# Token tile innermost in the three-pass dense products of a decoder step

## Chip, cores and metric

One NeuronCore of a Trainium2 chip runs the whole program. The metric is the device time of one execution in microseconds, and lower is better. Three executions of the kernel before gave 2957.78 us in the median.

## The reference, cut to what matters

One decoder layer is computed for 1024 new prompt tokens and 8 single sample tokens. Most of its arithmetic is in dense products with large weight matrices:

```
x = x + 0.5 * swiglu(rms_norm(x, ln_ffn1), ffn1_gate, ffn1_up, ffn1_down)     # 1024 -> 2816 -> 1024
z = rms_norm(x, ln_mix) @ w_in                                                  # 1024 -> 2848
...   # chunked gMLP gating and the RWKV-7 recurrence on z
x = x + concat(ya, yb) @ w_out
x = x + cross_attn(rms_norm(x, ln_xattn), mem_k, mem_v, xa_q, xa_o)
x = x + 0.5 * swiglu(rms_norm(x, ln_ffn2), ffn2_gate, ffn2_up, ffn2_down)
y = rms_norm(x, final_norm)
```

## The kernel before

**Layout.** Activations lie transposed, features on the 128 partitions and the 1032 tokens along the row, and the tokens are cut into three tiles t0, t1 and t2 of 344. A dense product is worked off in *units*: one unit makes 128 output features for all three token tiles, each tile in a PSUM bank of its own. Units alternate between two sets of three banks (`st` 0 uses banks 0 to 2, `st` 1 banks 3 to 5), so one set is emptied while the other is filled.

**Three passes for accuracy.** Weight and activation are each split into a high and a low float32r part, and three products are added up: low weight times high activation (line 372), high weight times low activation (line 373), high times high (line 374). The contraction over 1024 features has eight steps `k` of 128, in two *pieces* of four (`h` 0 and 1), because weights arrive in slots of four steps. So a unit has 8 x 3 x 3 = 72 matmuls of 344 columns, 36 in each piece. Where the contraction is 768 long (the `down` product of the last of three hidden groups), it has six steps, the second piece has two, and a unit has 54.

**The order within a piece** is set by `product`, which is called once for each token tile: it runs through the steps `k` and issues the three passes for each, all into that tile's bank. So a piece first does its 12 matmuls into t0's bank, then 12 into t1's, then 12 into t2's. The last matmul of a tile in piece 1 raises `mm[st]` by one, so `mm` tells of the tiles one by one; the last matmul of piece 0 raises `w_used`, which frees that weight slot.

**Around it.** SyncE loads raw weights; GpSimd splits each slot in two instructions (lines 345 and 350) as soon as `w_used` (piece 0) or `mm` of all tiles (piece 1) says that the slot is free. It does so for the unit after next. VectorE empties the banks, tile by tile, as `mm` rises: line 442 or 448 and on to 454 and 459 in the gate and up products (with ScalarE at 424 and 428 between them), line 482 in the down products, lines 532, 501 and 509 where the result also becomes the next product's split input (`residual_vector` with `split_vector`; ScalarE makes the high part at 492). There the loop handles tile c's bank first and then the split of tile c-1. Lines 585 and 1448 are plain emptying.

**Waits of TensorE.** A unit waits until the unit before last on its banks has been emptied (`evac`). A `down` product waits in its first unit, ahead of piece 0, for the first four hidden tiles, and ahead of piece 1 for all of them (`hid_lo`). `win_a` (first part of the input projection) and the first gate product of the second FFN wait in the same way for the split input (`x_lo`): half of it ahead of piece 0, all of it ahead of piece 1. After `w_out` come the transposes of the memory tokens, which wait for all banks (`mem_tensor_a`); after the input projection, the query projection and the last down product other work waits for all banks too (`prep_tensor`, `att_tensor`, `final_tensor`). The very first unit of the kernel has an order of its own, tile by tile (`tile_ready`).

Of the kernel before, what the change touches and what calls it, by code (L numbers as in the profile page):

```python
# [57 lines left out]
def program(nc, A, O):  # L58
# [4 lines left out]
    with ctx:  # L63
# [8 lines left out]
        def at(name, shape, off, dt=F):  # L72
            return nc.alloc_sbuf_tensor_at(name, shape, dt, offset=off)
# [22 lines left out]
        w_hi = at("w_hi", [P, 4, 4, P], arena_w + 8192, R)  # L96
        w_lo = at("w_lo", [P, 4, 4, P], arena_w + 16384, R)
# [6 lines left out]
        bank = [ctx.enter_context(nc.psum_tensor(f"bank{i}", [P, 512], F)) for i in range(8)]  # L104
# [115 lines left out]
        def S(name):  # L220
            if name not in sems:
                sems[name] = ctx.enter_context(nc.semaphore(name))
            return sems[name]
# [4 lines left out]
        w_used = [S(f"w_used{i}") for i in range(2)]  # L228
        mm = [S("mm0"), S("mm1")]
# [74 lines left out]
        def unit_steps(eng, ph, body, after=None):  # L304


            def run(i, s):
                for_u = ph["u0"] + s
                body(i, s, [((2 * for_u + h) % 4, (2 * for_u + h) // 4 + i) for h in (0, 1)])
                if after:  # L310
                    after(2 * i + s)
            pairs(eng, ph, lambda i: [run(i, s) for s in (0, 1)], static=after is not None)
            if ph["units"] % 2:
                i = ph["units"] // 2
                run(i, 0)

        def split_k(kt):
            return [(0, min(4, kt)), (4, kt - 4)]
# [35 lines left out]
        def multiply(pe, ph, piece_ready=None, tile_ready=None, after_first=None,  # L354
                     after=None):

            nt, width, kt = len(ph["toks"]), ph["width"], ph["kt"]

            def body(i, s, turns):
                st = (ph["u0"] + s) % 2
                pieces = list(zip((0, 1), turns, split_k(kt)))

                def product(h, slot, k0, nk, t):
                    t0, tn = ph["toks"][t]
                    out = bank[3 * st + t][0:width, 0:tn]
                    for k in range(nk):
                        a, b = w_hi[:, slot, k, 0:width], w_lo[:, slot, k, 0:width]
                        hi, lo = ph["hi"][:, k0 + k, t0:t0 + tn], ph["lo"][:, k0 + k, t0:t0 + tn]  # L370
                        first, last = k0 + k == 0, k0 + k == kt - 1
                        nc.tensor.matmul(out, b, hi, start=first, stop=False)  # L372
                        nc.tensor.matmul(out, a, lo, start=False, stop=False)  # L373
                        m = nc.tensor.matmul(out, a, hi, start=False, stop=last)  # L374
                    if h == 1:
                        m.then_inc(mm[st], 1)
                    elif t == nt - 1:
                        m.then_inc(w_used[slot // 2], 1)

                pe.wait_ge(evac[st], i * nt + ph["mm0"][st])  # L380
                if tile_ready and isinstance(i, int) and s == 0:
                    for h, (slot, turn), _ in pieces:
                        pe.wait_ge(split_done[slot], turn + 1)
                    for t in range(nt):
                        tile_ready(t)
                        for h, (slot, turn), (k0, nk) in pieces:
                            product(h, slot, k0, nk, t)
                    after_first()
                    return
                for h, (slot, turn), (k0, nk) in pieces:  # L390
                    if piece_ready and s == 0:
                        piece_ready(h)
                    pe.wait_ge(split_done[slot], turn + 1)
                    for t in range(nt):
                        product(h, slot, k0, nk, t)
                if after_first and isinstance(i, int) and s == 0:
                    after_first()
            unit_steps(pe, ph, body, after)

        def each_tile(eng, ph, fn, after=None):  # L400
# [1633 lines left out]
```

## Time and profile before

| | us |
|---|---|
| median of three runs (2954.82 to 2958.74) | 2957.78 |
| span of the profiled execution | 2956.9 |
| TensorE busy in it, matmuls | 2724.3 (92%) |
| VectorE, ScalarE, GpSimd busy | 1186.9, 527.8, 1230.9 |

The page gives the span of the profiled execution, from its first to its last instruction; it names no other time of that execution, and the span lies 0.9 us under the median. Line numbers (L372) are those of the kernel. PE is TensorE's matmul, PEld its weight load, DVE VectorE, ACT ScalarE, POOL GpSimd. A matmul's duration in the trace contains its way through the array, and matmuls overlap; what a matmul costs in a row of them is the distance from its start to the start of the next.

### The profile page before, as it was taken

To read this page: it belongs to the slowest core of one execution; us is meant where nothing else is said; L and a number is where in the kernel's file an instruction comes from. 1 tells how busy PE (TensorE), PEld (TensorE's weight loads), DVE (VectorE), ACT (ScalarE), POOL (GpSimd) and SP (SyncE) were. 2 spreads that over 40 slices of the span, in tenths; PEclk is the share of its full clock that TensorE was granted. 3 is DMA by queue.
4 is the path that set the end of the run, shared out by engine and by line. 5 is a ranking of instruction groups with operands and counts; after the bars stand their busy time and mean duration, and the time that the engine had idled before them with its cause. 6 is when DMAs were issued, how large, how long until landed. Compare 5 with 4: busy or idle time off the path is not lost.

```text
span 2956.9 us, 45589 instructions
## 1 busy us (share of the span) xinstructions
PE 2724.3 (92%) x17867; PEld 2604.0 (88%) x17867; DVE 1186.9 (40%) x2064; ACT 527.8 (18%) x1098; POOL 1230.9 (42%) x949
## 2 busy tenths in 40 slices
PE   5999999999999964988888798987999999999998
PEld 5999999999999962887876398986899999999997
DVE  6332233133614359556555553153353312331333
ACT  4110011011301012332324223012121100100112
POOL 4444444444544356423332446400444444444442
PEclk8999999999999986999998699998999999999999
DMA  3111111111321100000001214222211111111111
GB/s 108 46 46 47 47 48 47 46 46 41 109 61 44 41 31 0 1 1 1 1 1 68 97 47 121 92 86 86 91 45 46 46 48 48 47 46 46 46 38 73
DMA packets 220686, 150.24 MB, mean 51 GB/s; under 512 B 10831, under 2 KB 211113, under 8 KB 219946
## 3 DMA queue, kind: packets, MB, share of 16 engines
q1 hardware_dynamic: 217850, 135.11, 15.2%
q10 hardware_dynamic: 2256, 13.71, 1.2%
q8 instruction: 67, 1.10, 0.2%
q14 instruction: 33, 0.27, 0.0%
q0 software_dynamic: 480, 0.05, 0.0%
HBM read 134.80 MB, written 14.04 MB: 50 GB/s over the span
## 4 chain that ended last, share of the span: by engine, by line
PE 87%; DVE 7%; ACT 2%; issue 2%; DMA 0%; POOL 0%; SPq 0%; DVEq 0%; ACTq 0%; POOLq 0%
PE bank L372 24%; PE bank L374 23%; PE bank L373 23%; PE bank L1101 3%; PE bank L1107 2%; PE bank L1094 1%; PE bank L1539 1%; PE bank L1508 1%; PE bank L1572 1%; DVE TT L1014 1%; PE bank L1161 1%; PE bank L1132 1%; PE bank L1172 1%; DVE z L829 1%; PE bank L1173 0%
## 5 line engine op out<-in xcount | busy, mean ns | idle before, releaser
L345 POOL TENSOR_TENSOR w_hi<-raw,cst 128x512 fp32r<-128x512 f32 x366 | 464.2, 1268 | 1231.5 <-PE bank L374 1051.4
L372 PE MATMUL bank<-h_hi,w_lo 128*128 128x344 f32 x2856 | 915.4, 321 | 8.9 <-issue 7.5
L374 PE MATMUL bank<-h_hi,w_hi 128*128 128x344 f32 x2856 | 914.0, 320 | 0.0
L373 PE MATMUL bank<-h_lo,w_hi 128*128 128x344 f32 x2856 | 913.4, 320 | 0.0
L372 PEld LDWEIGHTS bank<-h_hi,w_lo 128*128 128x128 f32 x2856 | 536.0, 188 | 10.9 <-issue 9.2
L350 POOL TENSOR_TENSOR w_lo<-raw,w_hi 128x512 fp32r<-128x512 f32 (+1 forms) x398 | 514.1, 1292 | 64.7 <-ACT w_hi L342 35.0
L374 PEld LDWEIGHTS bank<-h_hi,w_hi 128*128 128x128 f32 x2856 | 536.7, 188 | 1.1
L373 PEld LDWEIGHTS bank<-h_lo,w_hi 128*128 128x128 f32 x2856 | 535.0, 187 | 1.4
L374 PE MATMUL bank<-hid_hi,w_hi 128*128 128x344 f32 x1056 | 337.8, 320 | 0.0
L372 PE MATMUL bank<-hid_hi,w_lo 128*128 128x344 f32 x1056 | 337.7, 320 | 0.0
L373 PE MATMUL bank<-hid_lo,w_hi 128*128 128x344 f32 x1056 | 337.6, 320 | 0.0
L482 DVE SCALAR_TENSOR_TENSOR x<-bank,x 128x344 f32 x120 | 62.0, 517 | 353.7 <-PE bank L374 353.7
L448 DVE TENSOR_TENSOR tmp<-bank,rstd 128x344 f32<-128x344 f32 x132 | 68.2, 517 | 338.2 <-PE bank L374 338.2
L374 PEld LDWEIGHTS bank<-hid_hi,w_hi 128*128 128x128 f32 x1056 | 199.0, 188 | 0.0
L372 PEld LDWEIGHTS bank<-hid_hi,w_lo 128*128 128x128 f32 x1056 | 198.7, 188 | 0.0
L373 PEld LDWEIGHTS bank<-hid_lo,w_hi 128*128 128x128 f32 x1056 | 198.3, 188 | 0.0
L424 ACT ACTIVATE gate_s<-gate_s 128x344 f32<-128x344 f32 x132 | 64.7, 492 | 729.6 <-DVE gate_s L442 729.6
L442 DVE TENSOR_TENSOR gate_s<-bank,rstd 128x344 f32<-128x344 f32 x132 | 67.8, 516 | 289.9 <-PE bank L374 289.9
L971 POOL TENSOR_TENSOR LoT<-LQ,cst 128x512 f32<-128x512 f32 x80 | 102.3, 1292 | 128.7 <-PE bank L1101 99.0
L428 ACT ACTIVATE hid_hi<-tmp 128x344 f32 (+1 forms) x132 | 64.9, 492 | 474.9 <-DVE tmp L454 474.9
L459 DVE TENSOR_TENSOR hid_lo<-tmp,hid_hi 128x344 f32 (+1 forms) x132 | 110.5, 863 | 0.0
L454 DVE TENSOR_TENSOR tmp<-tmp,gate_s 128x344 f32<-128x344 f32 x132 | 97.0, 735 | 13.8
(312 smaller groups left out, 3459.4 us busy)
## 6 DMA issues: line engine op xcount, KB each, us to landing
raw<-in_ffn_gate SPq DMA_DIRECT2D x88, 256.0 KB, 2.9
raw<-in_ffn_up SPq DMA_DIRECT2D x88, 256.0 KB, 2.9
raw<-in_ffn_down SPq DMA_DIRECT2D x80, 256.0 KB, 2.7
raw<-in_w_in SPq DMA_DIRECT2D x44, 256.0 KB, 2.8
cache<-in_cache_mem_k SPq DMA_DIRECT2D x8, 1024.0 KB, 4.9
cache<-in_cache_mem_v SPq DMA_DIRECT2D x8, 1024.0 KB, 4.9
x_save<-x ACTq DMA_DIRECT2D x1, 4128.0 KB, 12.5
x<-x_save ACTq DMA_DIRECT2D x8, 516.0 KB, 6.8
```

The source lines that it names most:

```text
L345: nc.gpsimd.tensor_tensor(w_hi[part], raw[part], cst[:, C_ONE:C_ONE + 1, 0:ph["width"]].to_broadcast([P, nk, ph["width"]]), ALU.mult)\
L350: nc.gpsimd.tensor_tensor(w_lo[part], raw[part], w_hi[part].bitcast(F), ALU.subtract).then_inc(split_done[slot], 1)
L372: nc.tensor.matmul(out, b, hi, start=first, stop=False)
L373: nc.tensor.matmul(out, a, lo, start=False, stop=False)
L374: m = nc.tensor.matmul(out, a, hi, start=False, stop=last)
L428: nc.scalar.activation(hi[:, ds(i, 1), tslice(t)], tmp[:, t:t + 1, :], ACT.Copy).then_inc(S("hid_hi"), 1)
L442: nc.vector.tensor_tensor(gate_s[:, t, :], bank[3 * sg + t][:, 0:344], rstd[:, t, :], ALU.mult).then_inc(evac[sg], 1)
L448: nc.vector.tensor_tensor(tmp[:, t, :], bank[3 * su + t][:, 0:344], rstd[:, t, :], ALU.mult).then_inc(evac[su], 1)
L454: nc.vector.tensor_tensor(tmp[:, t, :], tmp[:, t, :], gate_s[:, t, :], ALU.mult)\
L459: nc.vector.tensor_tensor(lo[:, ds(i, 1), tslice(t)], tmp[:, t:t + 1, :], hi[:, ds(i, 1), tslice(t)].bitcast(F), ALU.subtract).then_inc(S( ...
L971: nc.gpsimd.tensor_tensor(mats[q]["LoT"][:, :, :], mats[q]["LT"][:, :, :], cst[:, C_LVL + lv:C_LVL + lv + 1, :].to_broadcast([P, 4, P]), A ...
L1101: m = mmul(bank[2 * g + 1 - lv % 2][:, j * P:(j + 1) * P], part("LoT", g)[:, j, :], part("Ti", g)[:, j, :], start=True, stop=True)
```

## The change

The order of the matmuls within a piece is turned round. The steps `k` are now the outer loop, then the three passes, and the token tiles are innermost. One weight tile is used for t0, t1 and t2 in a row, which go to three banks. The low weight comes first, then the high weight twice (for the low and the high activation), so that the nine matmuls of a step have the weight order b b b a a a a a a, where they had b a a three times. Each tile's bank is now finished by one of the last three matmuls of piece 1, and these three raise `mm[st]`. `w_used` is raised as before by the last matmul of piece 0. The first unit of the kernel keeps its own order. The memory products `memk` and `memv` have one token tile, so their order stays the same.

```diff
+                def rows(h, slot, k0, nk):
+                    for k in range(nk):
+                        a, b = w_hi[:, slot, k, 0:width], w_lo[:, slot, k, 0:width]
+                        first, last = k0 + k == 0, k0 + k == kt - 1
+                        for j, (w, half) in enumerate(((b, ph["hi"]), (a, ph["lo"]), (a, ph["hi"]))):
+                            for t, (t0, tn) in enumerate(ph["toks"]):
+                                m = nc.tensor.matmul(bank[3 * st + t][0:width, 0:tn], w,
+                                                     half[:, k0 + k, t0:t0 + tn],
+                                                     start=first and j == 0, stop=last and j == 2,
+                                                     skip_group_check=True)
+                                if last and j == 2:
+                                    m.then_inc(mm[st], 1)
+                    if h == 0:
+                        m.then_inc(w_used[slot // 2], 1)
...
                     pe.wait_ge(split_done[slot], turn + 1)
-                    for t in range(nt):
-                        product(h, slot, k0, nk, t)
+                    rows(h, slot, k0, nk)
```

## Rows read from the trace of the kernel before

**Rows 1.** Page, chain that ended last: shares of the span by line.
```profile
PE bank L372 24%; PE bank L374 23%; PE bank L373 23%; PE bank L1101 3%; PE bank L1107 2%; PE bank L1094 1%; PE bank L1539 1%; PE bank L1508 1%; PE bank L1572 1%; DVE TT L1014 1%; PE bank L1161 1%; PE bank L1132 1%; PE bank L1172 1%; DVE z L829 1%; PE bank L1173 0%
```

**Rows 2.** Page, costliest groups: line, engine, tiles, shapes, count | busy us, mean ns | idle.
```profile
L374 PE MATMUL bank<-h_hi,w_hi 128*128 128x344 f32 x2856 | 914.0, 320 | 0.0
...
L374 PEld LDWEIGHTS bank<-h_hi,w_hi 128*128 128x128 f32 x2856 | 536.7, 188 | 1.1
```

**Rows 3.** Timeline (start us, duration us), TensorE, second gate/up phase to its end.
```profile
319.51 0.32 PE L372 MATMUL bank<-h_hi,w_lo 128*128 128x344 f32 x1
...
321.24 0.32 PE L374 MATMUL bank<-h_hi,w_hi 128*128 128x344 f32 x1
321.39 0.33 PE L372 MATMUL bank<-h_hi,w_lo 128*128 128x344 f32 x1
...
500.41 0.32 PE L372 MATMUL bank<-hid_hi,w_lo 128*128 128x344 f32 x1
```

**Rows 4.** Timeline, TensorE, and windows (clock behind the counts), start of the output projection.
```profile
1691.78 0.49 PE L372 MATMUL bank<-y_hi,w_lo 128*128 128x344 f32 x1
...
1694.65 0.48 PE L373 MATMUL bank<-y_lo,w_hi 128*128 128x344 f32 x1
...
1691.00:1694.90 3.90, 3.90 (x15) 3.90 (x14) 0.98 (x2) 2.79 (x5) 3.74 (x4) 0.50 1.03 416
```

**Rows 5.** Groups and timeline, TensorE, the one unit 32 columns wide (`win_d`).
```profile
L374 PEld LDWEIGHTS bank<-h_hi,w_hi 128*32 128x32 f32 x24 | 2.6, 108 | 1.1
...
1016.65 0.32 PE L374 MATMUL bank<-h_hi,w_hi 128*32 128x344 f32 x1
...
1027.44 0.32 PE L374 MATMUL bank<-h_hi,w_hi 128*32 128x344 f32 x1
```

**Rows 6.** Timeline, VectorE, ScalarE and GpSimd, up product to down product.
```profile
500.61 0.52 DVE L448 TENSOR_TENSOR tmp<-bank,rstd 128x344 f32<-128x344 f32 x1 [0.30 <-PE bank L374]
501.25 1.07 DVE L454 TENSOR_TENSOR tmp<-tmp,gate_s 128x344 f32<-128x344 f32 x1
502.25 2.03 DVE L459 TENSOR_TENSOR hid_lo<-tmp,hid_hi 128x344 f32 x2
...
502.45 0.49 ACT L428 ACTIVATE hid_hi<-tmp 128x344 f32 x1 [1.95 <-DVE tmp L454]
...
500.66 1.29 POOL L345 TENSOR_TENSOR w_hi<-raw,cst 128x512 fp32r<-128x512 f32 x1 [2.98 <-PE bank L374]
502.03 1.45 POOL L350 TENSOR_TENSOR w_lo<-raw,w_hi 128x512 fp32r<-128x512 f32 x1
506.41 1.29 POOL L345 TENSOR_TENSOR w_hi<-raw,cst 128x512 fp32r<-128x512 f32 x1 [2.93 <-PE bank L374]
```

**Rows 7.** Timeline, GpSimd, up product to down product of the group with six steps.
```profile
726.79 0.74 POOL L345 TENSOR_TENSOR w_hi<-raw,cst 128x256 fp32r<-128x256 f32 x1 [2.98 <-PE bank L374]
```

**Rows 8.** Timeline, VectorE, end of the output projection.
```profile
1782.95 0.52 DVE L532 SCALAR_TENSOR_TENSOR x<-bank,x 128x344 f32<-128x344 f32 x1 [0.46 <-PE bank L374]
1783.38 0.57 DVE L501 SCALAR_TENSOR_TENSOR h_lo<-x,vec,h_hi 128x344 fp32r<-128x344 f32 x1
1783.87 0.51 DVE L509 TENSOR_TENSOR tmp<-tmp,gate_s 128x344 f32<-128x344 f32 x1
```

**Rows 9.** Timeline, TensorE and GpSimd, second piece of the input projection's first unit.
```profile
800.30 0.43 PE L372 MATMUL bank<-h_hi,w_lo 128*128 128x344 f32 x1
800.56 0.32 PE L373 MATMUL bank<-h_lo,w_hi 128*128 128x344 f32 x1
...
800.49 1.34 POOL L345 TENSOR_TENSOR w_hi<-raw,cst 128x512 fp32r<-128x512 f32 x1 [2.87 <-PE bank L374]
```

**Rows 10.** Timeline, GpSimd, second piece of the second FFN's first unit.
```profile
2188.56 1.29 POOL L345 TENSOR_TENSOR w_hi<-raw,cst 128x512 fp32r<-128x512 f32 x1 [2.94 <-PE bank L374]
```

**Rows 11.** Timeline, VectorE and TensorE, query projection to attention.
```profile
1941.80 0.52 DVE L1448 TENSOR_TENSOR qT<-bank,rstd 128x344 f32 x1 [1.37 <-PE bank L374]
...
1942.38 3.72 PE L1508 MATMUL bank<-kT,qT 128*128 128x256 f32 x16 [0.72 <-DVE qT L1448]
```

## Prediction

> **What bounds the kernel now.** I read the chain that ended last first. The three lines of the dense product make up 70% of the span (24 + 23 + 23) [rows 1]: TensorE sets the time in the dense phases. The next question is what sets the pace there. In the timeline of a gate/up phase the distance from start to start counts, not the 320 ns of a matmul [rows 2]: from 319.51 to 500.41 us lie 1152 products, so 157.0 ns each, without a hole [rows 3]. With the clock granted at 0.50 (1.2 GHz) the same product takes 287 ns, 2.87 us for ten [rows 4]. Half of that, 143.5 ns, is what 344 columns would need at 2.4 GHz; so 13.5 ns of each warm interval are something else. The change could save that part, or lose more of it. A unit of 72 products takes 11.31 us, a piece of 36 takes 5.65 us.
>
> **Step 1: the pace of the products.** The change reorders 12,816 products: 167 units of 72 and 16 units of 54 make 12,888, less the 72 of the first unit. It removes no instruction. Before, the third product of each triple already has the weights of the second (L373 and L374 both use the high weight), and it still loads them: L374 has 2856 loads for 2856 matmuls, 188 ns each [rows 2]. So weights in common don't stop the load. Nor is the load's length on the path: in the unit that is 32 wide a load takes 108 ns rather than 188, and 69 intervals from 1016.65 to 1027.44 still average 156.4 ns [rows 5]. The move to another bank can be seen as well: the 13th product of the phase is the first into t1's bank, and it comes 0.15 us after the 12th (321.24 to 321.39), which is the common distance [rows 3]. Both features of the new order, same weights and another bank, thus occur in the rows, one at a time, and neither shows a saving. I take 0 ns. The bounds are -13.5 ns (all but the streaming) and, on the dear side, +1 ns, the difference between the two averages above (157.0 and 156.4) rounded up; times 12,816 that is -173 us and +13 us. The printed times have a grain of 10 ns, so a change of 1 ns for each product can't be excluded from them, and it would be worth 12.8 us.
>
> The Trainium skill speaks the other way. [...] "TensorE: Matmul & The Clock Gate", section "Wait — 56ns, not 53.3ns?", gives columns / 2.4 GHz plus about 2.5 ns for warm matmuls in a row, an estimate of 146 ns for 344 columns; no run here shows 344-column matmuls without loads, and the sum would be the first rival's if the new order got there.
>
> **Step 2: the banks are finished all at once.** This has a cost that can be read. Before, t0's and t1's banks are ready 24 and 12 products (3.8 and 1.9 us) ahead of t2's, and VectorE works on them while TensorE goes on. After, they are ready 0.31 and 0.16 us ahead. Within a phase that is free: the burst has the next unit's 11.31 us. At a phase's end somebody waits. I count time from the start of the last product (500.25 = 500.41 - 0.16 in rows 3 and 6). VectorE begins on t2 at +0.36 (500.61); after the change it begins on t0 at +0.05. The pace of its steps: 0.64 from emptying to the dependent product (500.61 to 501.25) [rows 6]; 0.43 and 0.49 from start to start in the residual loop, and about 0.42 from 509 to the next step [rows 8].
>
> There is one complication. VectorE steps with both inputs in SBUF stand still while GpSimd works and end about 0.37 us after its instruction: L454, begun at 501.25 while GpSimd ran from 500.66 to 501.95, ended at 502.32 (1.07 us); both L459 took 2.03 us together across GpSimd's second instruction, which ended at 503.48 [rows 6]. GpSimd runs from +0.41 to +1.70 and +1.78 to +3.23, and again from +6.16 (506.41), because the slots come free at the ends of the pieces, as before. Steps that read PSUM aren't held (0.52 us).
>
> *Up to down product, eight steps.* After: L448(t0) +0.05; L454 +0.69, held to 2.07; L448(t1) 1.99; L454 2.63, held to 3.60; L459(t0) 3.52; L448(t2) 3.95; L454 4.59 to 5.11; ScalarE 0.12 later for 0.49, to 5.72 [rows 6]; last L459 5.76 to 6.27. Piece 1 of the down product would start at 0.16 + 5.65 = +5.81. TensorE starts 0.06 after what it waits for and loses 0.11 on restarting (265 instead of 157 ns in a row where it waits already: 800.30 to 800.56) [rows 9]. So each costs 6.27 + 0.06 - 5.81 + 0.11 = 0.63 us; there are four, **2.5 us**. In the two groups with six steps GpSimd's instructions are shorter (0.74 us) [rows 7]; the same walk ends at about 5.3, inside the cover: 0. If the last L459 came 0.3 us later it would meet GpSimd's next instruction and cost 1.6 us more each: bounds 0 and 9 us.
>
> *Residual into the next product, twice.* Emptying t0 +0.05; L501(c-1) 0.48, held to 2.07; L509 1.99, held to 3.60; t1 3.52; L501 3.95; L509 4.44; t2 4.86; L501 5.29; L509 5.78; the last L501 at 6.20. GpSimd begins at +6.16 (2188.56, the last product having begun at 2182.40) [rows 10], so I take it as held, to 7.82. Piece 1 is due at 5.81: 7.82 + 0.06 - 5.81 + 0.11 = 2.2 us. Into the input projection it waits already (800.30 is 0.14 late) [rows 9], which with the restart is 0.25: 2.0 us more. Together **4.2 us**; 2.0 if neither is held.
>
> *Output projection.* GpSimd is idle there. Nine steps from +0.05 bring the emptying of t2 to +2.73, where it was at +0.36 (1782.95) [rows 8]. The memory transposes wait for it and all of the memory part stands behind: **2.4 us** in full.
>
> *Three plain ends* (input projection to its shift, query projection to attention, last down product to the final norm): TensorE waits for the last of the emptyings (1941.80, then 1942.38) [rows 11]. Three in a row from +0.05 start the last at +0.91 instead of +0.36: 0.55 each, **1.6 us**. Nothing hides these.
>
> Waits are not added elsewhere: SyncE's and GpSimd's queues are released at the same ends of the pieces.
>
> **The sum.** 2.5 + 4.2 + 2.4 + 1.6 = 10.7 us on the span of 2956.9, thus 2967.6; the median lies 0.9 us over that span, so **2968 us**, 0.36% slower. I call "same" what is within 0.2% (5.9 us), about what a measurement of this kernel can tell from none.
>
> **Rivals.**
> *A. The interval falls* (the other side). Place: all 12,816 products; 12.8 us for each ns; from 0.83 ns (10.7 / 12.8) the change stops being a loss, from 1.3 ns it is faster by over 0.2%. Loads skipped on the seven of nine intervals with weights in common: 12,816 x 7/9 x 13.5 = 135 us, so 2834. A bank that needs 13.5 ns before it is written again: 173 us, so 2795. With 1.5 ns it is 2949. Against the large ones speak the loads of L374 and the bank change [rows 2, 3]; against 1 or 2 ns only that no feature shows it. 14%, of which 4% for the large ones.
> *B. The cover holds.* VectorE's bursts fit into 5.65 us everywhere (held less than I think, or not at all). Then only 2.4 + 1.6 = 4.0 us stay: 2962. For it: the walk misses the cover by only 0.5 us at the four down products. 18%.
> *C. Held once more.* The last steps slip past +6.16 at the four down products as well: +1.6 each, 2975. 9%.
> *D. The interval grows* by 1 ns: 2981. 6%.
>
> **How the numbers follow.** My forecast (2964 to 2972 by its own bounds) has 53%. Slower by over 0.2%: 53 + 9 + 6 = 68%. Same: B, 18%. Faster: A, 14%. The range of 80% takes in the forecast, B and C: 2958 to 2976; A and D, 20%, are left out.
>
> **What would show it.** Right: start-to-start 157.0 ns in the phases; as many weight loads as matmuls; TensorE idle in front of L459's and L501's readers at six of the eight phase ends where it now runs through, 0.5 to 2.2 us each; the memory transposes 2.4 us later after the output projection. Wrong: any other interval inside a phase, since 1 ns of it outweighs all the ends together.

## The result, and the profile after

The changed kernel takes **2977.19 us** in the median of four runs (2976.25 to 2978.26), the kernel before 2957.93 us (four runs). The ratio is 1.0067 with a 95% interval of 1.0052 to 1.0081: slower by 19.3 us. The forecast was 2968 and the range ended at 2976. The direction was right, the size was not.

| | before | after |
|---|---|---|
| span of the profiled execution, us | 2956.9 | 2974.9 |
| one unit of 72 products, ns | 11307 | 11367 |
| one unit of 54 products (six steps), ns | 8493 | 8513 |
| the first of the four down products: time lost at the start of its piece 1, us | 0 | 0.62 |

The time of a unit is read throughout from the second gate/up phase: from the start of its first product to the start of the down product behind it, divided by its 16 units. It is the same to about a nanosecond in every phase of a kernel that holds no stall and no slow clock, while the total of a kernel moves by some 3 us either way from one execution to the next (before: 2954.7 to 2960.1 in 15 runs). So where an experiment was run once, its unit decides and not its total.

The chain that ended last, from the page of the changed kernel: one line now stands for the three of [rows 1].
```profile
PE bank L386 69%; PE bank L1115 3%; PE bank L1121 2%; PE bank L1108 1%; PE bank L1553 1%; PE bank L1522 1%; PE bank L1586 1%; DVE TT L1028 1%; PE bank L1175 1%; PE bank L1146 1%; PE bank L1186 1%; DVE z L843 1%; DVE tmp L523 0%; PE bank L1187 0%; PE bank L1086 0%
```

The costliest groups of the same page, which answer to [rows 2] (count, then busy us and mean ns).
```profile
L386 PE MATMUL bank<-h_hi,w_hi 128*128 128x344 f32 (+1 forms) x2832 | 597.8, 319 | 0.0
...
L386 PEld LDWEIGHTS bank<-h_hi,w_hi 128*128 128x128 f32 (+1 forms) x2832 | 470.4, 187 | 1.2
```
There are as many loads as matmuls, and they are as long as before. Nothing was skipped.

The timeline of TensorE at the two ends of the second gate/up phase (start us, duration us), which answers to [rows 3].
```profile
322.63 0.32 PE L386 MATMUL bank<-h_hi,w_lo 128*128 128x344 f32 x1
...
504.50 0.32 PE L386 MATMUL bank<-hid_hi,w_lo 128*128 128x344 f32 x1
```
1152 products in 181.87 us are 157.87 ns each, where they were 157.04. This is the first half of the loss: 60 ns in each of 166 units of 72 and 20 ns in each of 16 units of 54 make 10.3 us, an estimate from the two phases measured.

The second half is at the ends of the phases. The timeline of VectorE, GpSimd and TensorE behind the up product, which answers to [rows 6]; the last product of the phase began at 504.33.
```profile
504.38 0.52 DVE L462 TENSOR_TENSOR tmp<-bank,rstd 128x344 f32<-128x344 f32 x1 [9.92 <-PE bank L386]
...
504.74 1.30 POOL L345 TENSOR_TENSOR w_hi<-raw,cst 128x512 fp32r<-128x512 f32 x1 [3.05 <-PE bank L386]
...
505.02 1.39 DVE L468 TENSOR_TENSOR tmp<-tmp,gate_s 128x344 f32<-128x344 f32 x1
...
506.12 1.45 POOL L350 TENSOR_TENSOR w_lo<-raw,w_hi 128x512 fp32r<-128x512 f32 x1
...
506.96 0.98 DVE L468 TENSOR_TENSOR tmp<-tmp,gate_s 128x344 f32<-128x344 f32 x1
...
508.91 0.52 DVE L468 TENSOR_TENSOR tmp<-tmp,gate_s 128x344 f32<-128x344 f32 x1
...
510.20 0.52 DVE L473 TENSOR_TENSOR hid_lo<-tmp,hid_hi 128x344 f32 x1 [0.34 <-ACT hid_hi L442]
...
510.77 0.73 PE L386 MATMUL bank<-hid_hi,w_lo 128*128 128x344 f32 x3 [0.44 <-DVE hid_lo L473]
```
VectorE now begins on t0's bank 0.05 us after the last product began, two of its steps are held behind GpSimd, and the last step ends at 510.72. TensorE, which ran through here before, starts piece 1 only at 510.77, 0.60 us late, and loses 0.11 us more on restarting.

The residual into the second FFN (answers to [rows 10]): GpSimd, VectorE and TensorE; the last product ahead of it began at 2192.53.
```profile
2198.69 1.26 POOL L345 TENSOR_TENSOR w_hi<-raw,cst 128x512 fp32r<-128x512 f32 x1 [2.94 <-PE bank L386]
...
2198.73 1.60 DVE L515 SCALAR_TENSOR_TENSOR h_lo<-x,vec,h_hi 128x344 fp32r<-128x344 f32 x1
...
2200.38 0.73 PE L386 MATMUL bank<-h_hi,w_lo 128*128 128x344 f32 x3 [1.86 <-DVE h_lo L515]
```
The last L515 begins 0.04 us after GpSimd has started, is held for 1.60 us rather than 0.56, and TensorE waits for it.

The end of the output projection (answers to [rows 8]); its last product began at 1792.38.
```profile
1792.42 0.52 DVE L546 SCALAR_TENSOR_TENSOR x<-bank,x 128x344 f32<-128x344 f32 x1 [7.26 <-PE bank L386]
...
1795.10 0.51 DVE L546 SCALAR_TENSOR_TENSOR x<-bank,x 128x344 f32<-128x344 f32 x1
...
1795.72 2.87 PE L1433 MATMUL bank<-cst,mem_n 128*128 128x128 f32 x16 [3.02 <-issue]
```
The emptying of t2 is the third of VectorE's rounds and begins at +2.72; the memory transposes begin at +3.34. In the kernel before they began 0.98 behind the last product, so they are 2.36 us later.

How much of this reaches the next dense products differs from run to run. `slices_by_pass` (described below) finishes its banks in the same way and begins its transposes just as late. The window of the transposes in the changed kernel, then in `slices_by_pass` (the third column from the end is the granted clock):
```profile
1795.70:1798.60 2.90, 2.88 (x17) 2.90 (x18) 2.30 (x6) 1.94 (x5) 0.00 (x0) 0.65 0.01 3
```
```profile
1786.30:1788.40 2.10, 2.02 (x17) 1.98 (x18) 2.10 (x5) 1.32 (x3) 0.00 (x0) 1.00 0.00 0
```
The first dense product behind the memory part, in the kernel before, the changed kernel and `slices_by_pass`:
```profile
1850.95 0.42 PE L372 MATMUL bank<-h_hi,w_lo 128*128 128x344 f32 x1 [1.36 <-DVE v_n L1478]
```
```profile
1863.40 0.42 PE L386 MATMUL bank<-h_hi,w_lo 128*128 128x344 f32 x1 [1.36 <-DVE v_n L1492]
```
```profile
1852.49 0.42 PE L387 MATMUL bank<-h_hi,w_lo 128*128 128x344 f32 x1 [1.33 <-DVE v_n L1493]
```
From the last product of the output projection these are 68.36, 71.02 and 69.44 us. Ten traces, the changed kernel's among them, finish the three banks within the last three products: six show 69.4 to 69.5 us, four 70.9 to 71.0. Five have the old order in piece 1: 67.9 to 68.5 us. So of the 2.36 us either some 1 us or some 2.6 us arrives. The difference goes with the granted clock: 0.65 over the transposes here, against 1.00 in `slices_by_pass`, and 0.94 against 0.96 over the 384 memory products behind them.

### The profile page after: what moved, and what is told of

It reads as the page before. It is cut to its first block, busy times and chain, and to the rows that moved or that the text cites. A ratio compares the mean times of both kernels' runs of the same rounds, so it can differ in the third digit from the quotient of the medians.

```text
span 2974.9 us, 45589 instructions
## 1 busy us (share of the span) xinstructions
PE 2735.1 (92%) x17867; PEld 2612.4 (88%) x17867; DVE 1139.4 (38%) x2064; ACT 522.8 (18%) x1098; POOL 1234.9 (42%) x949
## 4 chain that ended last, share of the span: by engine, by line
PE 86%; DVE 8%; issue 3%; ACT 2%; DMA 0%; POOL 0%; DVEq 0%; SPq 0%; ACTq 0%; POOLq 0%
PE bank L386 69%; PE bank L1115 3%; PE bank L1121 2%; PE bank L1108 1%; PE bank L1553 1%; PE bank L1522 1%; PE bank L1586 1%; DVE TT L1028 1%; PE bank L1175 1%; PE bank L1146 1%; PE bank L1186 1%; DVE z L843 1%; DVE tmp L523 0%; PE bank L1187 0%; PE bank L1086 0%
## 5 line engine op out<-in xcount | busy, mean ns | idle before, releaser
L386 PE MATMUL bank<-h_hi,w_lo 128*128 128x344 f32 (+1 forms) x2832 | 602.6, 321 | 5.1 <-DVE h_lo L515 3.7
L386 PE MATMUL bank<-h_lo,w_hi 128*128 128x344 f32 (+1 forms) x2832 | 600.9, 320 | 0.0
L386 PE MATMUL bank<-h_hi,w_hi 128*128 128x344 f32 (+1 forms) x2832 | 597.8, 319 | 0.0
L386 PEld LDWEIGHTS bank<-h_hi,w_lo 128*128 128x128 f32 (+1 forms) x2832 | 474.6, 187 | 7.6 <-DVE h_lo L515 4.3
L386 PEld LDWEIGHTS bank<-h_lo,w_hi 128*128 128x128 f32 (+1 forms) x2832 | 477.8, 188 | 1.2
L386 PEld LDWEIGHTS bank<-h_hi,w_hi 128*128 128x128 f32 (+1 forms) x2832 | 470.4, 187 | 1.2
L386 PE MATMUL bank<-hid_hi,w_lo 128*128 128x344 f32 x1056 | 224.4, 321 | 1.7 <-DVE hid_lo L473 1.7
L386 PE MATMUL bank<-hid_lo,w_hi 128*128 128x344 f32 x1056 | 223.8, 320 | 0.0
L386 PE MATMUL bank<-hid_hi,w_hi 128*128 128x344 f32 x1056 | 222.9, 319 | 0.0
L468 DVE TENSOR_TENSOR tmp<-tmp,gate_s 128x344 f32<-128x344 f32 x132 | 126.6, 959 | 13.8
L1045 DVE TENSOR_TENSOR TT<-TT,bank 128x256 f32<-128x256 f32 x160 | 67.4, 421 | 83.0 <-PE bank L1121 79.8
```

What stands on the lines that cost most here:

```text
L386: m = nc.tensor.matmul(bank[3 * st + t][0:width, 0:tn], w, half[:, k0 + k, t0:t0 + tn], start=first and j == 0, stop=last and j == 2, skip ...
L468: nc.vector.tensor_tensor(tmp[:, t, :], tmp[:, t, :], gate_s[:, t, :], ALU.mult)\
L1045: TT(part("TT", g), part("TT", g), pair(2 * g + lv % 2), ALU.add)\
```

## The experiments

The question was why a reordering that removes and adds no instruction lengthens a unit by 60 ns. The unit of 11280 ns, which two orders of banks and weights reach, is the least seen; the others lie above it by multiples of 6.67 ns, up to the rounding: 4 such quanta in the kernel before, 13 in the changed one.

**Banks and weights.** `one_bank`:
```diff
-                                m = nc.tensor.matmul(bank[3 * st + t][0:width, 0:tn], w,
+                                end = last and j == 2
+                                m = nc.tensor.matmul(bank[3 * st + (t if end else 0)][0:width, 0:tn], w,
...
-                                                     start=first and j == 0, stop=last and j == 2,
+                                                     start=first and j == t == 0 or end and t > 0, stop=end,
```


> The changed kernel, but all products of a unit go to t0's bank, except the last three, which go to the three banks as they should. The sums are therefore mixed up; the number, size, weights and token slices of the products are those of the changed kernel. In it 1152 products of the second gate/up phase take 181.87 us, 157.87 ns each, where they took 157.03 before. Bank theory (a product that goes to another bank than the one before costs 0.83 ns): the interval falls back to 157.0 to 157.1 ns and the time to about 2966 us, since the phase ends stay as late. Weights theory (a product with the weights of the one before costs more) and slice theory (a jump to another token slice costs more): the interval stays at 157.87 and the time at 2977.

Measured: 11367 ns a unit, 2976.09 us (one run). `mixed_weights`:
```diff
-                                m = nc.tensor.matmul(bank[3 * st + t][0:width, 0:tn], w,
+                                m = nc.tensor.matmul(bank[3 * st + t][0:width, 0:tn], a if (3 * j + t) % 2 else b,
```


> The changed kernel, but low and high weights alternate from product to product, so that no product has the weights of the one before; some products therefore have the wrong weight. Banks and token slices are as in the changed kernel. Weights theory (repeated weights cost more; seven of nine products repeat them after the change, three of nine before): the interval falls to 157.0 ns or lower, to 156.4 if each repetition costs 1.9 ns, and the time to 2966 us or less. Bank theory and slice theory: 157.87 ns and 2977 us.

Measured: 11367 ns, 2978.46 us (one run). Neither moves the unit by a nanosecond. Writing three banks in turn costs nothing, and the same weights three times in a row neither cost nor save anything.

**The slices that are read.** `same_tokens` reads tile t0's slice for all three tiles:
```diff
-                                                     half[:, k0 + k, t0:t0 + tn],
+                                                     half[:, k0 + k, 0:tn],
```


> The changed kernel, but every product reads the tokens of t0 from the activation; the other two tiles are thus copies of the first. Weights and banks are as in the changed kernel. Slice theory: the interval falls from 157.87 to 157.0 ns, time about 2966 us. Bank theory and weights theory: 157.87 ns and 2977 us.

Measured: 11327 ns, 2973.87 us (one run). This is the first edit that moved the unit, and it touches only what is read as activation. It gave back 40 of the 60 ns, not all of them as the slice theory had it.

**The ends of the phases.** `rows_first` keeps the new order in piece 0 and goes back to the old one in piece 1:
```diff
-                    rows(h, slot, k0, nk)
+                    if h == 0:
+                        rows(h, slot, k0, nk)
+                    else:
+                        for t in range(nt):
+                            product(h, slot, k0, nk, t)
```


> Token tile innermost in piece 0 only; piece 1 keeps the order of the kernel before, so the three banks are finished 3.8 and 1.9 us apart as before. Both parts of the account (10.7 us from the interval, about 10 us from the phase ends) are separate: the phase ends cost nothing, and the interval costs half of its 60 ns in a unit of 72, thus 5.3 us in all: 2963 us, a ratio of 1.0018. If the late finish of the banks is not what costs at the phase ends, the ends stay: 2972 us. If the longer interval comes from the late finish (VectorE's burst beside TensorE) and not from the order, it goes away in full: 2958 us.

Measured: 2962.18 us, ratio 1.0013 (1.0004 to 1.0023), and 11327 ns a unit: TensorE at both ends of the second gate/up phase.
```profile
321.90 0.32 PE L386 MATMUL bank<-h_hi,w_lo 128*128 128x344 f32 x1
...
503.13 0.32 PE L386 MATMUL bank<-hid_hi,w_lo 128*128 128x344 f32 x1
```
181.23 us / 16 = 11327 ns. No down product and no residual stalls any more beyond what it did before, and the output projection's end is back. The whole cost of the ends thus hangs on piece 1's order. The rest, 20 ns a unit or 3.7 us, is the interval; measured were 4.8 us, with an interval of 1.2 to 6.8. The expected 30 ns a unit was wrong: halving the number of reordered products did not halve the extra time.

**Alignment.** `even_slices` moves the start of t1's slice from column 344 to 336; `aligned_after` and `aligned_before` move slices by 8 columns so that each starts at a multiple of 16 columns of its array, in the new order and in the old (all three read some columns of a neighbouring tile):
```diff
-                                                     half[:, k0 + k, t0:t0 + tn],
+                                                     half[:, k0 + k, (0, 336, 688)[t]:(0, 336, 688)[t] + tn],
```
```diff
+                                u0 = t0 + (k0 + k + t) % 2 * (8 if t == 0 else -8) if len(ph["toks"]) > 1 else t0
...
-                                                     half[:, k0 + k, t0:t0 + tn],
+                                                     half[:, k0 + k, u0:u0 + tn],
```


> The changed kernel, but the second token slice is read 8 columns (32 bytes) earlier, from column 336 on; the second tile's results are therefore shifted. Rows of the activation are 4128 bytes apart and slices 1376, so that each step from one tile to the next moves the start by half of 64 bytes; now the three slices of one step k start at the same place in 64 bytes. Theory of alignment (a product costs more where its slice starts at the other half than the slice before it): the starts change half 8 times in a unit instead of 56 times, and the unit falls from 11367 ns to 11327 ns or less. Theory of distance (a jump to another slice costs, wherever it starts): 11367 ns stays.

> The changed kernel, but every slice is read 8 columns earlier or later where that is needed to make all of them start at a multiple of 64 bytes from the first; results are shifted accordingly. Theory of alignment: no product starts at the other half, the unit falls below the 11327 ns that one slice for all tiles gave, and it is the same as that of the other aligned kernel in this set. Theory of distance: 11367 ns.

> The kernel before, with its order and tiles, but with every slice moved by 8 columns where needed so that all start at a multiple of 64 bytes from the first; results are shifted accordingly. In the kernel before the starts change half 20 times in a unit of 72, 11307 ns. Theory of alignment: the unit gets shorter, by a third of what the aligned form of the changed kernel gains, and ends at the same length as that. Theory of distance: it stays at 11307 ns, 60 ns below the aligned form of the changed kernel.

Measured (one run each): 11407 ns and 2981.9 us; 11380 ns and 2977.82 us; 11313 ns and 2959.55 us. Alignment to 16 columns falls as the cause: the aligned slices cost slightly more in both orders, and the distance between the orders stays (67 ns, where it was 60). That `even_slices` moves the unit by 40 ns again says that the place of the slices counts.

**Passes innermost.** `pass_inner` has the step outermost, then the tile, then the three passes:
```diff
-                        for j, (w, half) in enumerate(((b, ph["hi"]), (a, ph["lo"]), (a, ph["hi"]))):
-                            for t, (t0, tn) in enumerate(ph["toks"]):
+                        for t, (t0, tn) in enumerate(ph["toks"]):
+                            for j, (w, half) in enumerate(((b, ph["hi"]), (a, ph["lo"]), (a, ph["hi"]))):
```


> Steps outermost as in the changed kernel, but within a step the token tile is the middle loop and the three passes are the innermost: high, low, high activation of one token slice in a row, as in the kernel before, then the next slice. A unit of 72 took 11307 ns before and 11367 ns after the change; writing all to one bank and mixing the weights left it at 11367 ns, and reading one slice for all tiles brought it to 11327 ns. Theory of slices (what is paid for is the step from one slice's address to another's): here two of three products keep their slice and change only between the high and the low array, as before, so the unit falls to 11307 to 11327 ns. Theory of finishing (the sum of the order itself, whatever the addresses): it stays at 11367. The banks are finished 6 and 3 products (0.9 and 0.5 us) before the last rather than 2 and 1, so the phase ends should cost about what they do after the change, 0.4 us less at each: about 2964 us with 11307 ns, 2968 with 11327, 2975 with 11367.

Measured: 2954.41 us, ratio 0.9989 (0.9979 to 0.9998), and 11280 ns a unit:
```profile
319.67 0.32 PE L386 MATMUL bank<-h_hi,w_lo 128*128 128x344 f32 x1
...
500.15 0.32 PE L386 MATMUL bank<-hid_hi,w_lo 128*128 128x344 f32 x1
```
Its unit is 27 ns below that of the kernel before, and below every value that was expected. Its ends still cost a little: at the same down product as above the piece boundary takes 0.38 us, 0.22 more than a common interval.
```profile
505.64 0.32 PE L386 MATMUL bank<-hid_hi,w_hi 128*128 128x344 f32 x1
506.02 0.42 PE L386 MATMUL bank<-hid_hi,w_lo 128*128 128x344 f32 x1
```

**High and low array.** Three further orders, each run once. `before_aba` is the kernel before with the passes high high, low high, high low; `latin` deals the passes out over the tiles; `high_only` reads the high activation in place of the low one:
```diff
-                        nc.tensor.matmul(out, b, hi, start=first, stop=False)
-                        nc.tensor.matmul(out, a, lo, start=False, stop=False)
-                        m = nc.tensor.matmul(out, a, hi, start=False, stop=last)
+                        nc.tensor.matmul(out, a, hi, start=first, stop=False)
+                        nc.tensor.matmul(out, b, hi, start=False, stop=False)
+                        m = nc.tensor.matmul(out, a, lo, start=False, stop=last)
```
```diff
-                        for j, (w, half) in enumerate(((b, ph["hi"]), (a, ph["lo"]), (a, ph["hi"]))):
+                        three = ((b, ph["hi"]), (a, ph["lo"]), (a, ph["hi"]))
+                        for j in range(3):
                             for t, (t0, tn) in enumerate(ph["toks"]):
+                                w, half = three[(j + t) % 3]
```
```diff
-                        for j, (w, half) in enumerate(((b, ph["hi"]), (a, ph["lo"]), (a, ph["hi"]))):
+                        for j, (w, half) in enumerate(((b, ph["hi"]), (a, ph["hi"]), (a, ph["hi"]))):
```


> The kernel before with its three passes in the order high high, low high, high low, so that a slice is read high, high, low and the next slice high again. Theory T (a product costs up to 6.7 ns more where the array and the slice change in the same step; 16 such steps in a unit of the changed kernel, with 13 such quanta over 11280 ns): there are now 24 such steps, so some 19 quanta, 11407 ns a unit, and 2975 us. Theory U (the change of the array alone costs, high to low or back): two in three products as in the kernel before, so 11307 ns and 2957.5 us. Theory V (the jump to a slice that does not follow directly costs, whatever the array): as before, 11307 ns.

> The changed kernel with the three passes dealt out over the tiles: a step reads high t0, low t1, high t2, low t0, high t1, high t2, high t0, high t1, low t2. Each product goes to another bank than the one ahead of it, as in the change. Theory T: array and slice change together in 48 of 72 steps, so some 39 quanta of 6.7 ns, 11540 ns a unit, and some 3007 us. Theory U (the array alone): 48 changes of the array, as in the kernel before (48, 4 quanta), so 11307 ns, and 2966 us with the ends of the phases. Theory V (slices that do not follow directly): slices follow one another round in six to seven of nine steps, as in the change, so about 11367 ns and 2977 us.

> The changed kernel with the high activation read where the low one was, so the product of high weight and low activation is left out and the high one stands twice. The slices are read t0 t1 t2 three times in each step, all of one array. Theories T and U: no change of the array is left, so 11280 ns a unit and 2962 to 2963 us with the ends of the phases. Theory V (the jump back from t2 to t0 costs, whatever the array): 11367 ns and 2977 us as in the changed kernel.

Measured: 11307, 11367 and 11367 ns; 2953.48, 2977.08 and 2976.96 us. Theories T and U fall. Which of the two arrays a product reads makes no difference to the unit. `before_aba` reads tiles and steps in the sequence of the kernel before and has its unit; `latin` and `high_only` read them in that of the changed kernel and have its unit, as theory V wants.

**The slices apart from the rest.** Two kernels separate the sequence of slices from that of banks and weights, in both directions. `slices_by_pass` is the changed kernel and `slices_in_turn` is `pass_inner`, both with this edit:
```diff
+                                u0 = ph["toks"][j if nt > 1 else 0][0]
...
-                                                     half[:, k0 + k, t0:t0 + tn],
+                                                     half[:, k0 + k, u0:u0 + tn],
```


> The changed kernel, banks and weights in the changed order, but a product reads the token slice by its pass rather than by its tile, so the slices come as t0 t0 t0 t1 t1 t1 t2 t2 t2, as they do with the passes innermost (parts of the sums are of the wrong tokens). Theory V (the sequence of slices alone sets the interval): 11280 ns a unit, and with the ends of the phases as in the changed kernel 2961 to 2963 us. Rival W (it is the sequence of banks and weights together, or the program's order as such): 11367 ns and 2977 us.

> The opposite: passes innermost, banks and weights in that order, but a product reads the token slice by its pass, so the slices come as t0 t1 t2 t0 t1 t2, as in the change. Theory V: 11367 ns a unit, and 2954.4 + 178 units x 0.087 = 2970 us. Rival W: 11280 ns and 2954 us.

`slices_by_pass`, TensorE at both ends of the second gate/up phase:
```profile
319.90 0.32 PE L387 MATMUL bank<-h_hi,w_lo 128*128 128x344 f32 x1
...
500.38 0.32 PE L387 MATMUL bank<-hid_hi,w_lo 128*128 128x344 f32 x1
```
`slices_in_turn`, the same:
```profile
321.02 0.32 PE L387 MATMUL bank<-h_hi,w_lo 128*128 128x344 f32 x1
...
502.89 0.32 PE L387 MATMUL bank<-hid_hi,w_lo 128*128 128x344 f32 x1
```
180.48 / 16 = 11280 ns and 181.87 / 16 = 11367 ns. The banks and weights of the change with the slices of `pass_inner` run at `pass_inner`'s pace, and the other way round. This shows that **between these two orders the interval follows the sequence in which the token slices are read, and not that of banks and weights.** VectorE's burst at the end of a unit falls away as a cause too: `slices_by_pass` has it as late as the changed kernel. One thing was not separated: from the kernel before to either order the steps of weights and slices moved together, and no run moved the steps of the weights alone. The totals were 2958.83 us (2 to 4 us below what was expected: the stalls are there, but the end of the output projection cost 1.1 us rather than 2.7, and attention's stage and the start of the product behind it were faster in this execution) and 2970.47 us.

`one_slice` asks whether it is the jump from slice to slice that costs:
```diff
-                                                     half[:, k0 + k, t0:t0 + tn],
+                                                     half[:, 0, 0:tn],
```


> The changed kernel, but every product reads the slice of step 0 and tile t0 (so most of the activation is left out). There is no jump between slices left, only the change between the high and the low array. Theory V: 11280 ns a unit, 2961 to 2963 us with the ends of the phases. If reading one slice over and over costs something itself, or the order of banks and weights does, the unit is above that; as with t0 alone but all steps (11327 ns) under a theory in which only the token tile counts.

```profile
322.25 0.32 PE L386 MATMUL bank<-h_hi,w_lo 128*128 128x344 f32 x1
...
504.01 0.32 PE L386 MATMUL bank<-hid_hi,w_lo 128*128 128x344 f32 x1
```
181.76 / 16 = 11360 ns, 2975.83 us. Without any jump a unit still has 12 quanta over 11280. So theory V is right in that the slices decide, and its reason does not hold: the extra time needs no jump. Whether a jump adds some of its own is not shown.

**A kernel that beats both.** `hybrid` has `pass_inner`'s order in piece 0 and the old order in piece 1 (the edits of `pass_inner` and `rows_first` together).

> Piece 0 of every unit in the order step, token tile, pass (the nine products of a step read the slices high, low, high of t0, then of t1, then of t2); piece 1 tile by tile as in the kernel before. My theory: the interval goes by the order in which the activation slices are read, and the ends of the phases by the order of piece 1 alone. Then piece 0 takes 5640 ns as with the passes innermost throughout, piece 1 5640 to 5655 ns, a unit 11280 to 11295 ns, and no end of a phase costs more than before: 2952 to 2954 us against 2957.5, ratio 0.998 to 0.999, and 0.5 to 2.5 us below the kernel with the passes innermost in both pieces. The rival (the extra time of a unit lies in the change between pieces or in the waits there) gives 11307 ns and 2957.

Measured: **2951.05 us** in the median of 11 runs, before 2957.34 of 15, ratio 0.9978 (0.9969 to 0.9987). A unit takes 11280 ns:
```profile
319.85 0.32 PE L386 MATMUL bank<-h_hi,w_lo 128*128 128x344 f32 x1
...
500.33 0.32 PE L386 MATMUL bank<-hid_hi,w_lo 128*128 128x344 f32 x1
```
and the down product behind it passes from piece 0 to piece 1 at the common distance:
```profile
505.81 0.32 PE L386 MATMUL bank<-hid_hi,w_hi 128*128 128x344 f32 x1
505.97 0.32 PE L372 MATMUL bank<-hid_hi,w_lo 128*128 128x344 f32 x1
```
166 x 27 ns and 16 x 20 ns are 4.8 us; the measured gain is 6.3, somewhat more than the 3.5 to 5.5 that was expected, and the interval of the ratio, 3.8 to 9.2 us, holds both.

## Why the prediction came out as it did

**Step 1, the interval: wrong, and this is the whole miss.** The sum had 0 us for it, and it cost 10.3. It was put at 0 ns on the ground that repeated weights and another bank each occur in the rows of before and show nothing. That much held: `one_bank` and `mixed_weights` show 0 for both. But the change altered a third thing that the step did not list, the sequence of slices that are read, and this costs 60 ns a unit, 0.83 ns for each product. The step's own bound, +1 ns, came from the difference between two averages, 157.0 and 156.4, that was put down to nothing. The trace of before held a better sign of it. Its units are not uniform: TensorE at the start of a unit in the second gate/up phase, of its piece 1, and of the next unit.
```profile
330.81 0.32 PE L372 MATMUL bank<-h_hi,w_lo 128*128 128x344 f32 x1
...
336.48 0.31 PE L372 MATMUL bank<-h_hi,w_lo 128*128 128x344 f32 x1
...
342.12 0.32 PE L372 MATMUL bank<-h_hi,w_lo 128*128 128x344 f32 x1
```
Piece 0 takes 5.67 us and piece 1 5.64, though both have the same 36 products in the same order; what differs is the slots, the slices and what the other engines do meanwhile. The last of these is not it: in `slices_by_pass`, with the other engines' work as in the changed kernel, both pieces take 5640 ns, in the changed kernel 5673 and 5693. With the row of before the cost of the new order should have been called unknown, and rival D ("the interval grows by 1 ns: 2981") should have had more than its 6%. D and the forecast's ends together are what happened: 2957.9 + 10.3 + 10.6 = 2978.8, measured 2977.2. But D names no cause; that its 1 ns lies near the 0.83 is luck.

**Step 2, the ends: the stalls were right nearly to the tenth; what arrives of the output projection's was not.** Measured from the traces of the two profiled executions, against what was predicted:

| | predicted us | measured us |
|---|---|---|
| four down products, eight steps | 0.63 each | 0.62, 0.70, 0.70, 0.71 |
| two groups with six steps | 0 | 0 |
| residual into the input projection | 2.0 | 1.88 |
| residual into the second FFN | 2.2 | 2.13 |
| output projection to the next products | 2.4 | 2.66 |
| query projection to attention's first product | 0.55 | 0.55 |
| last down product to the end | 0.55 | 0.56 |
| input projection to `w_out` | 0.55 | 0.08 |
| sum | 10.7 | 10.6 |

The walk along VectorE's steps came out step by step: at the down product L468 held to +2.08 (2.07 predicted), the last L473 at +5.87 (5.76); at the residual the last L515 at +6.20 (6.20), held to 7.80 (7.82). Two rows say less than they seem to. For the input projection the stretch to `w_out`, 617 us of recurrence, lies between 616.7 and 617.3 us in five traces with the old order in piece 1, so a 0.55 can't be told from the 0.08 there. And the 2.4 us of the output projection were taken "in full". The transposes did begin 2.36 us later, but in six of ten traces only about 1.1 us reached the next products; that the profiled execution shows 2.66 is partly luck with the clock. Rival B (the cover holds) is out with the stalls, rival C as well: at the down products no step was held a second time. Rival A's two mechanisms fell with `one_bank` and `mixed_weights` and with the number of loads. That the order can shorten the interval is so all the same: `pass_inner` and `hybrid` show 27 ns a unit less, 0.37 ns for each product.

**What the sum left out.** The stretch from the query projection to the next product took 3.3 us less than in the profiled execution of before, in spite of the 0.55. The windows of its first 55 us, before and then after (length, busy times, then the granted clock ahead of the last two columns):
```profile
1942.40:1997.40 55.00, 45.01 (x280) 41.47 (x281) 37.48 (x136) 13.03 (x42) 0.00 (x0) 0.89 0.35 116
```
```profile
1955.90:2010.90 55.00, 44.99 (x307) 41.57 (x307) 37.48 (x136) 14.24 (x44) 0.00 (x0) 0.94 0.39 130
```
In the same time more products were done (307 against 280), at a granted clock of 0.94 rather than 0.89. `before_aba`, whose dense products run at before's pace, shows 0.94 there too and 3.8 us less, so the new order is not needed for it. Over all traces the way from the last product of the query projection to the next one took 145.3 to 149.1 us; the kernel before has the longest. What sets the clock in that stretch was not tried. In the other direction the first gate/up phase lost 1.1 us more than its share of the interval: near its start 19 products ran at the pace of the lower clock, 287 ns, where 10 did before. So 10.3 + 10.6 - 3.8 + 1.1 = 18.2 us account for the 18.0 us between the two spans. The last two terms, and the part of the 10.6 that is the output projection's, vary over the traces whatever the order, so this sum closes for this pair of executions only.

**What stays open.** By what rule the slices set the interval. It is deterministic, comes in quanta of 6.67 ns over many products, is blind to bank, weight and array, is not alignment to 16 columns and appears without any jump between slices. Nor has a piece a price of its own: in the old order piece 1 takes 5641 ns in the kernel before, and 5652 in `rows_first` behind a piece 0 in the new order. No rule in the slices' places that was tried on these kernels accounts for all their units.

## What to carry to other kernels

Before a loop order is changed for the sake of weights or banks, list all that the order changes, the addresses read included, and look in the trace for parts that should be equal and are not: a difference of 25 ns between two like pieces was the hint at a term of 10 us. A multi-bank order also gives away the head start of the engine that empties the banks; the stall itself can be read off the trace before the change to a tenth of a microsecond, though not how much of it reaches the end of the program. It hangs on the order of the last piece alone, so a new order can be had in the others without it. Where a term is a fraction of a nanosecond times ten thousand, a single look at one unit settles it better than many totals.

## What the hardware showed that was not expected

The least mean interval of 344-column products over a unit was 156.67 ns, reached with two orders of banks and weights. The sequence of the slices alone moves the mean between that and 157.87 ns (`slices_by_pass`, `slices_in_turn`), and a shifted start of one slice brings it to 158.4 ns (`even_slices`, 11407 ns a unit). Rereading a single slice is no help (157.8 ns). Single intervals are not equal even in the fastest order, 152 to 161 ns within one unit of `pass_inner`, and they repeat from unit to unit. And a VectorE step with both inputs in SBUF that began 0.04 us after GpSimd's instruction took 1.60 us rather than 0.56 and ended 0.38 us behind it. The granted clock over the same 16 transposes, begun behind a pause of 3.02 us, was 0.65 in one kernel and 1.00 in another.
